# The stages behind the input projection in plain f32, with the rows laid out in two and four column groups of TensorE

**Profiler page.** The page is one execution under the profiler, slowest core; times in us unless marked ns, Lnnn a source line. Parts: engine busy times, 40 slices in busy tenths (PEclk is TensorE's granted clock), DMA queues, the critical chain, the costliest instruction groups (busy, mean ns, idle before and its releaser), DMA issues.

```text
span 1104.4 us, 11615 instructions; the slowest of 8 cores (1097.4 to 1104.4 us)
## 1 busy us (share of the span) xinstructions
PE 969.9 (88%) x4350; PEld 587.5 (53%) x4350; DVE 778.1 (70%) x794; ACT 575.0 (52%) x639; POOL 418.9 (38%) x205
## 2 busy tenths in 40 slices
PE   2849999877888987999989998899899999999996
PEld 1538877544543443545665554455455555555443
DVE  4748358688965977942246789678588878977675
ACT  3246410334433645722226775657475767766663
POOL 2114431256452463410003354535444545544342
PEclk9979999989997898999899999999999999999999
DMA  9642432463666875999609999999799999999993
GB/s 275 181 162 64 148 115 77 156 227 116 242 217 228 297 245 201 331 336 326 242 21 331 344 337 334 356 317 332 277 327 334 342 327 337 338 345 340 338 341 134
DMA packets 41104, 285.38 MB, mean 258 GB/s; under 512 B 5053, under 2 KB 5597, under 8 KB 8059
## 3 DMA queue, kind: packets, MB, share of 16 engines
q1 hardware_dynamic: 37608, 265.13, 71.1%
q0 software_dynamic: 2288, 12.25, 3.3%
q10 hardware_dynamic: 1152, 7.26, 2.0%
HBM read 282.80 MB, written 1.82 MB: 258 GB/s over the span
## 4 chain that ended last, share of the span: by engine, by line
PE 42%; DVE 13%; DMA 5%; POOL 4%; issue 4%; ACT 3%; DVEq 0%; ACTq 0%; POOLq 0%
PE ps L954 41%; DVE ring_l L1701 9%; DMA ring<-in_w 5%; POOL ring_l L665 3%; ACT hi_tail L702 2%; DVE mem_t L1386 1%; DVE ta_l L1386 1%; DVE h L1386 1%; PE ps L1212 0%; POOL gwx L640 0%; DVE tg L1386 0%; DVE h L1395 0%; DVE m_ssd L1386 0%; DVE mix_h L1398 0%; ACT nat L702 0%
## 5 line engine op out<-in xcount | busy, mean ns | idle before, releaser
L1701 DVE TENSOR_TENSOR ring_l<-ring,hi_tail 128x1024 fp32r<-128x1024 f32 x284 | 436.2, 1579 | 98.4 <-ACT hi_tail L702 97.2
L702 ACT ACTIVATE hi_tail<-ring 128x1024 fp32r<-128x1024 f32 x384 | 399.8, 1058 | 182.6 <-PE ps L954 142.5
L665 POOL TENSOR_TENSOR ring_l<-ring,hi_tail 128x1024 fp32r<-128x1024 f32 x100 | 288.5, 2889 | 352.3 <-ACT hi_tail L702 352.2
L954 PE MATMUL ps<-hi_tail,ta_h 128*65 128x512 f32 x320 | 129.5, 405 | 13.5 <-POOL ring_l L665 8.3
L954 PE MATMUL ps<-ring_l,ta_h 128*65 128x512 f32 x320 | 127.4, 398 | 0.0
L954 PE MATMUL ps<-hi_tail,ta_l 128*65 128x512 f32 x320 | 127.4, 398 | 0.0
L954 PE MATMUL ps<-hi_tail,hid_h 128*65 128x512 f32 x256 | 101.7, 397 | 7.8 <-POOL ring_l L665 6.1
L954 PE MATMUL ps<-hi_in,xp_h 128*112 128x512 f32 (+2 forms) x192 | 69.9, 364 | 41.8 <-DVE xo_l L1386 21.6
L954 PE MATMUL ps<-hi_tail,hid_l 128*65 128x512 f32 x256 | 100.7, 393 | 0.0
L954 PE MATMUL ps<-ring_l,hid_h 128*65 128x512 f32 x256 | 100.5, 392 | 0.0
L592 POOL TENSOR_TENSOR ring_l<-ring,hi_in 128x1024 fp32r<-128x1024 f32 (+1 forms) x24 | 51.9, 2166 | 113.7 <-ACT hi_in L702 113.7
(11 more groups left out here) (346 smaller groups left out, 1490.1 us busy)
## 6 DMA issues: line engine op xcount, KB each, us to landing
ring<-in_w SPq DMA_DIRECT2D x236, 1024.0 KB, 9.8
ring<-in_w_mem SPq DMA_DIRECT2D x4, 1024.0 KB, 9.3
xp_t<-in_xp_t SPq DMA_DIRECT2D x4, 920.0 KB, 15.4
xn<-in_xn ACTq DMA_DIRECT2D x4, 920.0 KB
ring<-in_w_bc SPq DMA_DIRECT2D x4, 528.0 KB, 6.6
xn<-in_mem_n ACTq DMA_DIRECT2D x2, 1024.0 KB
mem_t<-in_mem_t POOLq DMA_DIRECT2D x1, 2048.0 KB, 9.0
ring<-in_cache_kt SPq DMA_DIRECT2D x2, 1024.0 KB, 8.4
```

The lines of the kernel that those rows point to most:

```text
L665: pool.tensor_tensor(ring_l[sl][:, w], ring[sl][:, w], hi_tail[i % HB_TAIL][:].bitcast(F32), ALU.subtract).then_inc(s.lo_p, 1)
L702: act.activation(out, in_, func, **kw).then_inc(sm, 1)
L954: return pe.matmul(bank_ap, lhsT, rhs, start=start, stop=stop, skip_group_check=share)
L1701: v.tensor_tensor(ring_l[sl][:, w], ring[sl][:, w], hi_tail[i % HB_TAIL][:].bitcast(F32), ALU.subtract).then_inc(s.lo_v, 1)
```

**Old kernel.**

| what | before |
|---|---|
| median of 3 runs | 1107.07 us |
| profiled execution, own time | 1106.15 us |
| span of its slowest core (cores 1097.4 to 1104.4) | 1104.4 us |
| TensorE matmuls, busy | 969.9 us (88%), 4350 of them |
| VectorE busy | 778.1 us (70%) |
| ScalarE busy | 575.0 us (52%) |
| GpSimd busy | 418.9 us (38%) |
| VectorE low parts in the tail (284) | 436.2 us |
| ScalarE high parts in the tail (384) | 399.8 us |
| GpSimd low parts in the tail (100) | 288.5 us |
| DMA, bytes and mean rate | 285.38 MB, 258 GB/s |
| granted TensorE clock, mean of that core | 0.958 |

**Computes.**

```
def trunk_layer(h, mem_k, mem_v, st, start_pos, p):
    proj = rmsnorm(h, norm_mix_g) @ w_in               # 2048 columns in four mixer groups and more
    ...                                                # SSD | S5 | short conv | pool, each 512 wide
    mix = mix * rsqrt(mean(mix * mix, group) + EPS) * mix_out_g
    h = h + mix @ w_out                                # 2048 x 2048
    q = (rmsnorm(h, norm_xa_g) @ w_q)                  # 2048 x 2048, 4 heads of 512
    s = einsum('bthd,bmhd->bhtm', q, mem_k) * (XA_HEAD_DIM ** -0.5)     # 256 memory tokens
    o = einsum('bhtm,bmhd->bthd', softmax(s), mem_v)
    h = h + o @ w_o                                    # 2048 x 2048
    h = h + square(relu(rmsnorm(h, norm_mlp_g) @ w_up)) @ w_down        # 2048 x 8192, 8192 x 2048
    return h, new_state
y = rmsnorm(h, final_norm_g)                           # for 512 prompt rows and 8 sample rows
# mem_k = rmsnorm(mem, norm_mem_g) @ w_k ; mem_v likewise with w_v (prompt); the sample rows use cached keys and values
```

**Modification.** Behind the input projection no high and low parts are made; the tail multiplies f32 by f32. A unit of w_out, w_q, w_o, w_up and w_down is now one contracted tile by all 2048 columns. Its first half of `used` is four matmuls of 64 stationary columns (the own rows), two column groups of the array to a PSUM bank; the second is four matmuls of 32 stationary columns (the sample's row and 31 zeros), four column groups to one bank. The own rows of h lie as 128 partitions by 1024 (two halves of the columns), the sample as one row in each of four groups of 32 partitions. A unit of w_v is two contracted tiles by 1024. Turning an activation back takes two transposes of a 128 x 512 block in f32 and four small products for the sample, once per stage (w_up: once for each of four groups of 16 units). The plain memory is loaded outside the ring, through GpSimd's queue. The input projection is unchanged.

```diff
-            def unit(n, bank, xs, rows, first, last):
-                for hh in range(2):
-                    g = tail_end(n) - 1 + hh
-                    pe.wait_ge(*low_done(g))
-                    for kk in (2 * hh, 2 * hh + 1):
-                        w = slice(512 * (kk % 2), 512 * (kk % 2) + 512)
-                        i = three(ps[0:rows, bank, :], xs[kk][0], xs[kk][1], hi_tail[g % HB_TAIL][:, w],
-                                  ring_l[SLOT[n]][:, 512 * kk:512 * kk + 512], first and kk == 0, last and kk == 3)
-                    i.then_inc(s.used, 1)
+            def unit(n, banks, x, first, last):
+                pe.wait_ge(*arrived(n))
+                w = slot(n)
+                for i in range(4):
+                    half_ = slice(OWN * (i % 2), OWN * (i % 2) + OWN)
+                    m = mm(ps[half_, banks[i // 2], :], x[:, 0:OWN], w[:, GW * i:GW * i + GW], first, last, True)
+                m.then_inc(s.used, 1)
+                for i in range(4):
+                    m = mm(ps[32 * i:32 * i + 32, banks[2], :], x[:, OWN:RX], w[:, GW * i:GW * i + GW], first, last, True)
+                m.then_inc(s.used, 1)
...
+            def turn(bank, src):
+                for j in range(4):
+                    i = pe.transpose(ps[:, bank, P * j:P * j + P], src[:, P * j:P * j + P], idn)
+                return i
+            def turn_sample(bank, src):
+                for j in range(4):
+                    i = mm(ps[:, bank, 4 * j:4 * j + 4], src[:, P * j:P * j + P], smp, True, True)
+                return i
...
+            def stage(u0, banks, x, ready, after=lambda k: None):
+                for k in range(KT):
+                    if k % 8 == 0:
+                        pe.wait_ge(*ready(k // 8))
+                    unit(u0 + k, banks, x[:, k, :], k == 0, k == KT - 1)
+                    after(k)
...
             def key_unit(...):
-                for kk in range(4):
-                    x = slice(OWN * (kk % 2), OWN * (kk % 2) + OWN)
-                    i = mm(ps[x, bank, :], tb_f[:, k0 + kk, 0:OWN], slot(n)[:, 512 * kk:512 * kk + 512], kk < 2, kk >= 2, True)
+                for x in range(4):
+                    half_ = slice(OWN * (x % 2), OWN * (x % 2) + OWN)
+                    m = mm(ps[half_, KSET[hd][x // 2], :], tb[:, i, 0:OWN], w[:, GW * x:GW * x + GW], i % 4 == 0, i % 4 == 3, True)
...
-            def hi_to(g):                               # ScalarE
-                    go(hi_tail[i % HB_TAIL][:], ring[sl][:, w], ACT.Copy, s.w_hi)
-            def lo_to(g):                               # VectorE, and the same on GpSimd
-                        v.tensor_tensor(ring_l[sl][:, w], ring[sl][:, w], hi_tail[i % HB_TAIL][:].bitcast(F32),
-                                        ALU.subtract).then_inc(s.lo_v, 1)
...
-    w += [tiles(a["w_out"], 512 * n, 512 * n + 512, *kgs[g]) for g in OUT_ORDER for n in range(4)]
+    w += [a["w_out"][512 * g + P * j:512 * g + P * j + P] for g in OUT_ORDER for j in range(4)]
```

More of the change, by code:

```diff
@@ L65 @@
 U_K = U_Q + 16
[L66 to L69, removed]
+U_CK = U_K + 4
+U_CV = U_K + 18
+U_V = U_CV + 2
+U_O = U_V + 16
 U_UP = U_O + 16
-U_DOWN = U_UP + 68
-N_UNIT = U_DOWN + 64
+U_DOWN = U_UP + 64
+N_UNIT = U_DOWN + 68
 def u_k(i):
[L76 to L88, removed]
-def u_kv(q):
[L92 to L100, removed]
+    return U_K + i + 2 * (i >= 4)
+def u_kv(q):
+    return U_DOWN + 9 * q + 16
+DOWN = [n for n in range(U_DOWN, N_UNIT) if n not in [u_kv(q) for q in range(KG)]]
+OTHERS = {U_CK: "cache_kt", U_CK + 1: "cache_kt", U_CV: "cache_v", U_CV + 1: "cache_v", **{u_kv(q): "w_mem" for q in range(KG)}}
 SLOTS_IN, SLOTS = 4, 8
@@ L105 @@
 HALF = 1024
[L106 to L112, removed]
+HB_IN, HB_OWN = 3, 3
+RX = 96
 def own_by_pool(g):
@@ L172, in constants @@
     c[:R, K_VAL + NT] = 1.0
-    c[:, K_FOLD:K_FOLD + OWN] = p[:, None] % OWN == np.arange(OWN)[None, :]
+    c[:, K_TWO:K_TWO + P] = p[:, None] % OWN == p[None, :] % OWN
+    for n in range(4):
+        c[32 * n, K_SMP + n] = 1.0
     return c
@@ L885, in _ @@
             go(s5y[:], s5y[:], ACT.Sigmoid, s.sig_rdy)
-            hi_to(3)
             act.wait_ge(s.yo_done, 1)
             act.wait_ge(s.xdt_rdy, 4)
-            hi_to(9)
             group_norms(2)
             def rows_norm(L):
[L894 to L897, removed]
+                for b in range(3):
+                    act.wait_ge(s.h_add, 3 * L + b + 1)
+                    if L == 0 and b == 0:
@@ new lines, in mixed @@
+            def mixed(j):
+                for g in range(4):
+                    act.wait_ge(s.pm_done, 4 * j + g + 1)
+                    for k in range(4 * g, 4 * g + 4):
+                        go(pm[:, k, 2 * j:2 * j + 2, :].rearrange("p a b -> p (a b)"), ps[:, PM_BANK[j][g % 2], P * (k % 4):P * (k % 4) + P],
+                           ACT.Copy, s.pm_ev, scale=gains[:, 3, k:k + 1])
+            keys_out(0)
+            act.wait_ge(s.ss_ask, 1)
+            go(p_s[:], p_s[:], ACT.Exp, s.ss_exp, bias=smx[:, 8:9], accum_out=smx[:, 9:10])
@@ new lines, in _ @@
+            keys_out(1)
+            keys_out(2)
+            probabilities(0)
+            mixed(0)
+            keys_out(3)
+            act.wait_ge(s.n_turn, 3)
+            act.wait_ge(*unit_done(U_CV + 1))
+            go(nas[:], ps[:, SA[2], :], ACT.Copy, s.n_rdy)
+            probabilities(1)
+            mixed(1)
+            act.wait_ge(s.n_turn, 11)
+            for b in range(2):
+                act.wait_ge(*unit_done(U_V + 8 * b + 7))
+                go(nat[0][:, b, :], ps[:, SA[b], :], ACT.Copy, s.n_rdy)
@@ L1224, in fold_nat @@
-            def fold_nat(m):
-                pe.wait_ge(s.nat_rdy, m + 1)
-                pe.wait_ge(s.nat_ev, m - 1)
-                for j in range(4):
-                    i = mm(ps[:, TB[m % 2], OWN * j:OWN * j + OWN], nat[:, m % 2, P * j:P * j + P], fold, True, True)
-                i.then_inc(s.nat_t, 1)
-            def units(bank, u0, t_hi, t_lo, ready, count=KG):
-                for q in range(count):
-                    pe.wait_ge(*ready(q))
-                    unit(u0 + q, bank, pairs(t_hi, t_lo, 4 * q), R, q == 0, q == count - 1)
+            def unit(n, banks, x, first, last):
[8 more added lines that the diff above has]
+                m.then_inc(s.used, 1)
@@ new lines, in turn, with sums @@
+            def turn(bank, src):
+                for j in range(4):
+                    i = pe.transpose(ps[:, bank, P * j:P * j + P], src[:, P * j:P * j + P], idn)
+                return i
+            def turn_sample(bank, src):
+                for j in range(4):
+                    i = mm(ps[:, bank, 4 * j:4 * j + 4], src[:, P * j:P * j + P], smp, True, True)
+                return i
+            def sums(L):
+                pe.wait_ge(s.h_sq, 3 * L + 3)
+                for b in range(2):
+                    mm(ps[:, TB[1], 32:33], two, sst[:, b:b + 1], b == 0, b == 1)
+                mm(ps[:, TB[1], 33:34], ones, sst[:, 2:3], True, True).then_inc(s.h_sum, 1)
@@ new lines, in turn_h @@
+            def turn_h(L):
+                for b in range(2):
+                    pe.wait_ge(s.h_add, 3 * L + b + 1)
+                    turn(TB[b], hh[:, b, :]).then_inc(s.h_turn, 1)
+                pe.wait_ge(s.h_add, 3 * L + 3)
+                pe.wait_ge(s.h_ev, 3 * L + 1)
+                turn_sample(TB[0], hq).then_inc(s.h_turn, 1)
+            def stage(u0, banks, x, ready, after=lambda k: None):
[4 more added lines that the diff above has]
+                    after(k)
@@ new lines, in _, with query_after @@
+            for o in range(4):
+                if o == 2:
+                    turn_mix(2)
+                    turn_mix(3)
+                pe.wait_ge(s.mixt_ev, o + 1)
+                for j in range(4):
+                    unit(U_OUT + 4 * o + j, SA, mx[:, 4 * OUT_ORDER[o] + j, :], o == 0 and j == 0, o == 3 and j == 3)
+            turn_h(0)
+            pe.wait_ge(s.h_ev, 3)
+            def query_after(k):
+                if k == 1:
+                    pe.wait_ge(s.h_ev, 3)
+                    sums(0)
+                    for t in range(2):
+                        i = mm(ps[:, SA[2], P * t:P * t + P], rs[:, 5 + t:6 + t].to_broadcast([P, P]), idn, True, True)
+                    i.then_inc(s.rm_done, 1)
@@ new lines, in _, with key_unit @@
+            stage(U_Q, SB, ta, lambda b: (s.h_ev, 3), query_after)
+            for b in range(2):
+                pe.wait_ge(s.n_rdy, b + 1)
+                turn(TB[b], nat[0][:, b, :]).then_inc(s.n_turn, 1)
+            pe.wait_ge(s.n_rdy, 3)
+            pe.wait_ge(s.rm_ev, 1)
+            turn_sample(SA[2], nas).then_inc(s.n_turn, 1)
+            def key_unit(i):
+                n, hd = u_k(i), i // 4
+                pe.wait_ge(*arrived(n))
+                w = slot(n)
+                for x in range(4):
+                    half_ = slice(OWN * (x % 2), OWN * (x % 2) + OWN)
```

(211 more changed lines are left out.)

579 lines of the change are left out of this document (208 added, 371 removed).

**Forecast.** The weights' DMA was to set the pace, TensorE close behind: DMA 647 + 6 us from about 362, plus 12, gives 1027; TensorE 688 from 358.9 gives 1047; with stalls partly hidden 1050 us, range 1018 to 1095.

**After the run.** The edit saved 5.2% of the run time.

The new kernel takes 1048.3 us (median of 4 runs, 1047.15 to 1051.39), beside 1107.14 us for the kernel before (median of 4, 1103.32 to 1108.9). The ratio is 0.948, with a 95% interval of 0.945 to 0.951: faster by 5.2%. Its profiled core spans 1045.0 us, against 1104.4 us before. All times leave out executions in which the cores of a die ran at a lower granted clock and took longer.

The account below looks back on a forecast made before the run.

Parts of the forecast that it names:

- the DMA sets the pace: Behind the input projection: weights' DMA at 337 GB/s mostly sets the pace, 3.11 us per 1.05 MB unit.
- three steps of 0.93 us: New unit on TensorE: two pairs and one group of four, 0.93 us each as read from w_k, 2.8 us.
- the way to the other side: Whole tail: sample's matmuls run two at a time or slower, 3.7 us a unit, about 1205 us; chance of slower 0.16.
- The two sums: Whole kernel: DMA's sum, counted from about 362, gives 1027 us; TensorE's, counted from 358.9, gives 1047 us.
- 80 and 45: TensorE's sum: 80 us for scores, mixing, turns and memory keys, 45 us for stage ends.
- two stretches with slow queues: Kernel before: 350 to 450 at 253 to 259 GB/s (parts), 550 to 575 at 36 GB/s (attention).
- The hole: Kernel before, 550 to 575: queues carry 36 GB/s because eight slots are full while TensorE does attention.

Follow-up runs that it names:

- second trace: The new kernel unchanged, run again on one of the experiments' chips: 1045.6 us (median of 3), ratio 0.939 to the kernel before, span 1040.9 us.

**Why the prediction was right.**

The main cause of the measured outcome: in the kernel before, the queues that carry the weights, 340 GB/s when full and 3.1 us for a unit of 1.05 MB, missed 70.3 us of the tail between 350 and 1000 us by standing still or running slow; in the new kernel they miss 7.9 us. The difference, 62.4 us, accounts for the 59.4 us by which the span fell. A program with the kernel before's TensorE work, but without the high and low parts of the weights, missed 28.1 us of DMA and spanned 1061.3 us: some 43 of the 59 us are the parts' doing. The other 16 are a difference of two: the new kernel wins 28 us more between the last additions to h behind w_out and behind w_o, where the attention, w_k and w_v have a new form, and behind that 11 us are given back. One piece of the 28 was measured by itself: with the second half of the scores and the mixing put ahead of all units of w_v, and not between them, the new kernel reaches the last addition behind w_o 9 to 12 us later and spans 1051.6 us in place of 1045.0 and 1040.9 in its two traces.

- **What bounds the tail.** I had said that the DMA sets the pace at 3.11 us a unit with TensorE close behind at 2.8, and it does: with the sample's products left out, 1 us of TensorE's 2.87 us a unit, the kernel kept 340 GB/s and fell by 8.9 us only. From the last additions to h behind w_o to those behind w_down, kernel before and new kernel take the same time: 416 us (679.4 to 1095.4) and 415 us (618.4 to 1033.6). That is not because the parts were free there: with the kernel before's products and no parts the stretch takes 405 us (647.7 to 1052.3). The new kernel gives these 11 us back, and most of them go to the sample's products: without them the stretch takes 407.1 us, beside 414.8 in the new kernel's second trace.
- **The price of the new unit.** Predicted as three steps of 0.93 us, 2.8 us, on the condition that the sample's four products of 32 columns run side by side; measured 1.87 us for the two pairs and 1.00 us for the four, 2.87 us. This condition carried the sum. With the sample's products put on two column groups in place of four they cost 1.85 us a unit and the kernel spans 1187.9 us; the way to the other side that I had priced at about 1205 us, with a unit of 3.7 us, is real, and measured 3.71. (Its 1205 was added up wrongly: 176 times 0.93 on top of 1047 is 1211.) In the kernel before, without parts and with f32 products of 65 columns, no column groups, a unit is 3.43 us and the kernel takes 1173.8. The Trainium skill ("TensorEngine Tiling (Array Packing)", Theoretical Speedup) states up to 2x for a small dimension of at most 64 and up to 4x for one of at most 32; the steps of 0.93 and 1.00 us, where a single f32 product of 65 columns takes 0.86 (3.43 / 4), come to 1.8x and 3.4x. Pairs in one unbroken row come to 2.0x: 20 of them on w_v took 17.3 us, 0.86 each.
- **The two sums.** For the DMA I had the last weights at 1015 us and 12 us behind them, 1027 in all; for TensorE 1047 us; and 1050 us for both together, with stalls that are partly hidden. The time is 1048.3, the span 1045.0. The last weights land about 1022 us into the span (the queues are busy for 0.26 of the window from 1020 to 1030), 7 us later than I had it; from 350 to 400 alone the queues lost 5.7. The last addition to h starts at 1033.6: TensorE is 11 us behind when the DMA ends, and 22 us stand behind the last weights where I had 12. TensorE's sum was the nearer one, and two of its terms missed in opposite directions. The units cost 176 times 2.87, 505 us and not 493. For all that TensorE does or waits for between w_out's first product (360.7) and the last addition to h, other than these units and 60 us for w_k and w_v, 108 us are left, where I had estimated 125 (80 and 45). That the forecast came within 2 us of the time is in part luck.
- **Where the gain comes from, the step that was mis-sized.** I named two stretches with slow queues, 350 to 450 and 550 to 575, the first the parts' doing and the second the attention's. Both are real, and the total was not built on them but on the new kernel's own terms, so it held. But the parts held the queues up in more places than these: they cost 23.5 us from 350 to 450, and then 7.8 us in the attention and about 11 in the rest of the tail, which I had taken for evenly fed (307 GB/s from 750 to 800). In numbers, I expected 1080 to 1092 us without the parts, with 20 us won in w_out alone, and it was 1063.9: 18 us won in w_out, 14 up to the end of w_o, 11 behind it.
- **The attention.** The hole was put down to eight full slots while TensorE frees none, and the experiments bear this out: with the parts left out it stayed, 27.5 us lost from 500 to 600; in the new kernel, with 12 us between the last unit of w_k and the first product on w_v, the windows show 338 to 343 GB/s; with 33 us there, 208 GB/s for 25 us. The order accounts for 9 to 12 of the 28 us; what the others are was not tried part by part. The traces show two candidates: w_k with the sample's scores took 67 us for 18 units without the parts (458.0 to 524.5), longer than their DMA of 56, so that the ring was full before the hole began, and 46 us in the new kernel (465.9 to 511.8); and the plain memory no longer holds two slots until the mixing ends.

**What to carry to other kernels.**

Measure a tail that streams weights by what its DMA misses from its best rate, window by window. Between the kernel before, the one without the parts, the new one and the one with its attention in a row, that sum matched the changes of the span within 4 us, where the busy time of the engines, over a millisecond of it removed, did not. It doesn't see the work that is left when the DMA ends: without the sample's products it fell by 2.1 us, and the span by 7.4. f32 weights can be multiplied as they are, and the rounding into parts saved, if the few stationary columns are spread over column groups so that TensorE stays under the time of the transfer; with the parts left out and no column groups the kernel became slower, 1173.8 us. Let TensorE free a slot before the ring's worth of transfers (here eight units, 25 us) is used up: with 33 us between two releases the queues ran dry, and of the 9 to 12 us by which the next stage came later at most 2 were won back.

**What the runs showed of the hardware that was not expected.**

A pair of f32 products of 128 x 64 by 512 in two column groups takes 0.86 us when pairs follow one another (20 of them in 17.3 us), as long as one product of 65 columns takes without groups (3.43 / 4). A change between 64 and 32 stationary columns adds some 0.14 us: two pairs take 1.87 us, four products of 128 x 32 by 512 in four column groups 1.00 us, and a unit with two changes is 2.87 us, three times 0.86 and twice 0.14. Two pairs on w_k, between products without column groups, took 1.86 us as well, so that the step of 0.93 us that the prediction took from there is 0.86 and half of such a change. With only two groups of 32 columns in turn, two pairs take 1.85 us, as two pairs of 64 columns do. In these runs one, two or four products side by side took the same 0.86 us, whatever their width; what counts is how many groups are at work.
